# Order of squares, weight splits and weight loads in the value projection of a forgetting-attention kernel

**Profile.** How to read it: one execution, slowest core, us unless ns; L and a number is a source line. 1 busy time by engine, 2 the same in 40 slices (tenths; PEclk the granted TensorE clock), 3 DMA queues, 4 the chain that set the end, 5 groups by cost and what they waited for, 6 DMA issues and landing times.

```text
span 312.5 us, 4296 instructions; the slowest of 8 cores (306.4 to 312.5 us)
## 1 busy us (share of the span) xinstructions
PE 290.1 (93%) x1662; PEld 251.5 (80%) x1662; DVE 167.3 (54%) x287; ACT 144.6 (46%) x223; POOL 114.4 (37%) x69
## 2 busy tenths in 40 slices
PE   6799989987999999999999999999999997496995
PEld 6799989977999988887878888787878785283685
DVE  2447402453720374854466574745484879439773
ACT  3534633825411376834526262543425354555580
POOL 3000000092300235454281909185635447334630
PEclk9999999997999999999999999999999999867699
DMA  6999297128154159362223222224221126897201
GB/s 128 309 323 307 76 263 255 50 72 248 69 180 164 69 149 319 122 250 76 92 69 101 69 102 68 103 76 160 70 79 68 64 67 200 279 287 248 72 3 67
DMA packets 15703, 45.12 MB, mean 144 GB/s; under 512 B 1969, under 2 KB 2865, under 8 KB 15682
## 3 DMA queue, kind: packets, MB, share of 16 engines
q1 hardware_dynamic: 15394, 44.58, 44.5%
q10 hardware_dynamic: 288, 0.26, 0.3%
HBM read 44.25 MB, written 0.59 MB: 143 GB/s over the span
## 4 chain that ended last, share of the span: by engine, by line
PE 73%; DMA 10%; DVE 7%; ACT 5%; issue 3%; POOL 1%; SPq 0%; ACTq 0%; DVEq 0%
PE ps L592 40%; PE ps L531 20%; DMA wraw<-w_units 10%; PE ps L661 4%; PE ps L627 2%; PE ps L641 2%; PE ps L619 1%; PE ps L647 1%; DVE sz L1016 1%; DVE kt_ L851 1%; POOL xh L477 1%; PE ps L676 1%; DVE wsp L851 1%; ACT lp L724 1%; DVE ps L974 1%
## 5 line engine op out<-in xcount | busy, mean ns | idle before, releaser
L592 PE MATMUL ps<-xh,wsp 128*128 128x512 f32 x224 | 81.3, 413 | 0.0
L592 PEld LDWEIGHTS ps<-xh,wsp 128*128 128x128 f32 x224 | 42.2, 188 | 10.9 <-issue 2.5
L531 PE MATMUL ps<-wsp,xh 128*128 128x336 f32 (+2 forms) x192 | 46.6, 328 | 3.7 <-DVE xl L868 3.7
L592 PE MATMUL ps<-xl,wsp 128*128 128x512 f32 x112 | 44.1, 394 | 0.0
L477 POOL TENSOR_TENSOR wsp<-wraw,wsp 128x1024 fp32r<-128x1024 f32 (+1 forms) x10 | 22.8, 2275 | 58.3 <-ACT wsp L700 58.3
L531 PEld LDWEIGHTS ps<-wsp,xh 128*128 128x128 f32 x192 | 34.1, 193 | 4.2 <-DVE xl L868 2.3
L531 PE MATMUL ps<-wsp,xl 128*128 128x336 f32 (+2 forms) x96 | 31.3, 326 | 0.0
L477 POOL TENSOR_TENSOR pt<-wraw,pt 128x768 fp32r<-128x768 f32 (+1 forms) x2 | 6.2, 3096 | 68.1 <-ACT pt L700 68.1
L807 ACT ACTIVATE lp<-lp,nmax 128x512 f32<-128x512 f32 x16 | 11.2, 724 | 40.3 <-DVE nmax L995 40.3
L592 PEld LDWEIGHTS ps<-xl,wsp 128*128 128x128 f32 x112 | 21.2, 190 | 2.9
L974 DVE TENSOR_TENSOR ps<-ps,rstd_b 128x512 f32<-128x512 f32 x16 | 11.1, 694 | 22.8 <-PE ps L592 22.8
(11 more groups left out here) (189 smaller groups left out, 600.9 us busy)
## 6 DMA issues: line engine op xcount, KB each, us to landing
wraw<-w_units SPq DMA_DIRECT2D x30, 512.0 KB, 4.6
cb<-scratch SPq DMA_DIRECT2D x8, 512.0 KB, 4.2
v<-x_t SPq DMA_DIRECT2D x7, 512.0 KB, 14.5
v<-w_units SPq DMA_DIRECT2D x5, 512.0 KB, 6.2
lp<-x_n SPq DMA_DIRECT2D x4, 512.0 KB, 9.4
cb<-x_n SPq DMA_DIRECT2D x4, 512.0 KB, 11.0
cb<-scratch SPq DMA_DIRECT2D x16, 128.0 KB, 2.9
wraw<-w_units SPq DMA_DIRECT2D x4, 384.0 KB, 7.2
```

What stands on the lines that cost most here:

```text
L531: m = mm(ps[:, t, 0:w], (xh, xl)[S_HALF[e]][:, k, t * P:(t + 1) * P], w_split(u, M_HALF[e])[:, k % 2 * w:(k % 2 + 1) * w], start=(k == 0 a ...
L592: i = mm(ps[:, bank, 0:rhs.shape[-1]], lhs, rhs, start=(first and e == 0 and kind != "G"), stop=(last and e == MMS - 1))
```

**Starting point.**

| | before |
|---|---|
| median of 3 runs | 312.89 us (311.03 to 316.13) |
| profiled execution, its own time | 314.32 us |
| its span, on the slowest core (core 5) | 312.5 us (cores: 306.4 to 312.5) |
| TensorE matmul busy | 290.1 us (93%) |
| VectorE, ScalarE, GpSimd busy | 167.3, 144.6, 114.4 us |
| mean granted TensorE clock, core 5 | 0.967 |
| chain of waits | TensorE 73%, DMA 10%, VectorE 7%, ScalarE 5%, issue 3% |

**Task.**

```python
h = rmsnorm(x, ln_pre)                       # x * rsqrt(mean(x*x) + eps) * g
q, k, v, z, fl = split(h @ w_in)             # 4 x 1024 columns and 16 forget logits
cum = cumsum(log_sigmoid(fl + b_f), axis=tokens)
logits = q @ k.T * 64**-0.5 + cum[t] - cum[s]      # causal
o = softmax(logits) @ v                      # per head
y = (o * silu(z)) @ w_out
x1 = x + rmsnorm(y, ln_post)
out = x1 + (p @ ple_w_proj) * sigmoid(x1 @ ple_w_gate + ple_b_gate)
```

**Change tried.** ScalarE squares rows 0 to 3 after the split of unit 4 and before those of units 5 and 6, and rows 4 to 7 before the split of unit 7. SyncE requests unit 7 right behind units 5 and 6, ahead of rows 4 to 7 and of the core's own rows; the rest keeps its order. With KK = 4, STAGES = 4, TT = 8 and EARLY_END = 7:

```diff
             load_unit(4)
             for t in range(STAGES):
                 load_rows(t)
-            load_unit(5)
-            load_unit(6)
+            for u in range(KK + 1, 2 * KK):
+                load_unit(u)
             for t in range(STAGES, TT):
                 load_rows(t)
             sp.dma_start(xq_first[:], xq).then_inc(xq_in, 16)
             sp.dma_start(xq_raw[:].rearrange("p (k n) -> p k n", k=KT), xq_t).then_inc(xq_t_in, 16)
             sp.dma_start(bf[:], f_bias).then_inc(bf_in, 16)
-            for u in range(7, FIRST_Q):
+            for u in range(2 * KK, FIRST_Q):
                 load_unit(u)
...
-            for u in range(KK, EARLY_END):
-                split_hi(u)
+            split_hi(KK)
             for t in range(STAGES):
                 square_rows(t)
+            for u in range(KK + 1, EARLY_END):
+                split_hi(u)
...
                 if c == 0:
+                    for t in range(STAGES, TT):
+                        square_rows(t)
                     for u in range(EARLY_END, 2 * KK):
                         split_hi(u)
-                    for t in range(STAGES, TT):
-                        square_rows(t)
                     act.wait_ge(xq_in, 16)
```

**Forecast.** TensorE was taken to carry the time between 20 and 74 us, busy except for two gaps. Gaps of 1.2 and 3.6 us plus 1.4 us of clock sum to 6.2 us: 312.9 to 306.7 us, range 304.5 to 310 us.

**Outcome.** Run time went down by 0.71%.

The kernel after takes 310.83 us (median of 20 runs, 309.09 to 313.07), the kernel before in the same comparison 313.76 us (20 runs). The ratio is 0.9929, with a 95% interval of 0.9909 to 0.9948: 0.7% faster, some 2.2 us, where 6.2 us were forecast, and outside the range of 304.5 to 310 us. The ratio leaves out a few runs, such as one of 338.78 us, in which cores of a die ran slower at a lower clock, so it is not that of the two medians.

The account below looks back on a forecast made before the run.

Parts of the forecast that it names:

- The first gap, 1.2 us: TensorE idle at the second value chunk's opening, PSUM bank 0 undrained; early squares let ScalarE drain in time, gain 1.2 us.
- The second gap, 3.6 us: TensorE idle before the transposes, awaiting ScalarE's bank 0 drain of chunk one; series starts near 40 us, whole 3.6 us goes.
- 1.4 us would come back from the clock: After the second gap TensorE was granted 0.50 for 2 us, 0.80 for the next 2; without it 1.4 us returns.
- Later stages move along: Stages after the gaps are ordered by TensorE's progress, so they should move along; the range allows late stages giving some back.
- 1.2 + 3.6 + 1.4 = 6.2, and 312.9 - 6.2 = 306.7 us: Sum of both gaps and the clock term, 6.2 us, subtracted from the whole kernel's 312.9 us, giving 306.7 us.
- The rival, rows and units queueing against each other until TensorE starves, 315 us: Row three lands after 39 us on the slowest core, chunk one's splits hold TensorE, clock falls: 315 us; no separate chance.

**Why the prediction was wrong in its size.**

**The first gap, 1.2 us, would go because the squares use the time in which ScalarE waits for weights.** Right where it was: the squares ran early (from 26.4 to 31.8 us on core 2), and no core waits for a drain at that place. But of 16 core executions of the kernel before that were traced only one had this gap of 1.19 us and one 0.16 us.

**The second gap, 3.6 us, would go because the series that ends in unit 11's split starts earlier.** The mechanism was right on the core that was read: unit 7's split moved from 51.99 us to 43.63 us, unit 11's from 71.09 to 60.70 us, where it waits for TensorE as foreseen, and the transposes follow without idle time. Only the start of the series was forecast too early, near 40 us: four squares ended at 43.6 us ahead of it. As unit 11's split then waited 6.19 us for TensorE, that cost nothing. No core of the kernel after waits before the transposes. ScalarE's order is enough for it: with that alone the kernel took 0.9899 of the time before, beside 0.9888 for the whole change on the same chip.

**1.4 us would come back from the clock, which had fallen to its lower level behind the gap.** Right for that core: the third chunk took 33.67 instead of 35.20 us, 1.5 us. But in that trace only the two cores with gaps of 3.59 and 4.54 us lost clock there; behind 3.06 us and less it stayed at 1.00. In a second trace only the core with 4.69 us did.

**Later stages move along.** Right: the slowest core of before had its V projection done 6.5 us earlier and was done 6.4 us earlier (so near to 6.2 us in part by luck: it started 1.7 us later in the second execution, and a pause of 2.0 us was missing there). With a gap of 4.09 us put back on every core, the cores of one die took 6.3 us longer, 4.1 for the gap and 2.2 for what followed it, and the mean of three such dies was 6.2 us higher. Nor is anything given back: behind the V projection the 8 cores took 203.8 and 204.5 us in the two traces of the kernel before, and 204.4, 203.9 and 204.3 us in three of the kernel after. Only the chip told of at the end of this section may be an exception.

**1.2 + 3.6 + 1.4 = 6.2, and 312.9 - 6.2 = 306.7 us.** This step failed. It took the terms of one core, the slowest, and subtracted them from a time that is the maximum of eight. The page shows the core on which everything of the kind had come together; of the others two had no gap. Over two traces of the kernel before, the gap was 0 to 4.69 us and 1.8 us in the mean of 16; with the low clock behind it 2.2 us (the second chunk's end to the third's took 36.8 us in the mean, and 34.5 us without a gap). The mean span of the cores fell by about that: 1.8 us on one chip (308.9 to 307.1) and 2.0 us on another (308.4 to 306.4). The slowest core fell by somewhat more, 2.6 us (312.0 to 309.4) and 3.6 us (311.4 to 307.9) in the mean of the same runs, and not by 6.4 us, since without the gap another core sets it. The main cause of the measured 0.7% is thus: a wait that was worth 6.4 us on the core that was read and some 2 us on the mean one was taken away, and the time went from the core with the longest wait to the next slowest.

A bound could be read from the trace of before. Core 0 had no gap, hence nothing to gain, and had a span of 309.4 us. The profiled execution took 1.8 us more than its longest span (314.32 and 312.5 us), so 309.4 + 1.8 = 311.2 us was, by estimate, the least that this execution could have become. It is no floor for the kernel, as the cores run differently in other executions: the kernel after takes 310.8 us, and 12 of its 20 runs lie below 311.2 us. But 306.7 us could be seen to be out of reach.

What sets the slowest core now is known from one trace only. On core 2 of the kernel after TensorE starts its work at 8.68 us, at the late end, and the third chunk ends 1.3 us behind the mean of the cores; behind it the core loses another 0.4 us. Its window from 10 to 14 us and that of core 4, which started at 8.77 us (the granted clock stands behind the busy times), and then matmuls of the first chunk on core 2 and, behind the dots, on core 4:

```profile
10.00:14.00 4.00, 4.00 (x16) 4.00 (x15) 1.46 (x2) 0.96 (x1) 0.00 (x0) 0.50 1.01 302
10.00:14.00 4.00, 4.00 (x17) 4.00 (x17) 1.72 (x3) 1.96 (x2) 0.00 (x0) 1.00 1.00 311
...
12.18 0.76 PE L531 MATMUL ps<-wsp,xh 128*128 128x336 f32 x2
13.86 0.76 PE L531 MATMUL ps<-wsp,xh 128*128 128x336 f32 x2
14.65 0.47 PE L531 MATMUL ps<-wsp,xh 128*128 128x336 f32 x2
...
12.27 0.76 PE L531 MATMUL ps<-wsp,xh 128*128 128x336 f32 x2
13.78 0.47 PE L531 MATMUL ps<-wsp,xh 128*128 128x336 f32 x2
```

The granted clock reads 0.50 on one and 1.00 on the other, yet 16 and 17 matmuls ran in the same 4 us, a pair in 0.76 us on both: in this first stretch the column's 1.00 can't be trusted, the durations can. They turn to 0.47 us at 14.6 us on core 2 and at 13.8 us on core 4, after some 20 and some 16 slow matmuls. The Trainium skill, page "TensorE: Matmul & The Clock Gate", section "Part 1: The HAM clock gate (the "warmup" mystery)", calls the number of slow matmuls at a kernel's start run-variable; these rows agree. The mean clock of a core holds that error of the column: 7 us recorded at 0.50 lower it by 0.011, which is as much as the 0.965 of the slowest core differs from the 0.975 of all cores over 20 runs of the kernel after. So how much of the slowest core's time is due to its clock stays open.

**The rival, rows and units queueing against each other until TensorE starves, 315 us,** did not come: the last of the four early squares ended at 31.8 us on core 2, 6 us before the first drain, and at 32.8 us or earlier on every core.

Open is why one of the three chips on which experiments ran showed no gain for half of the change. ScalarE's order alone was at 0.9991 there and the early request of unit 7 alone at 1.0007, both without a gap in their traces, while with 24 instead of 6 warm-up matmuls the old and the new order still differed by 1.75 us. On that chip the clock fell to 0.81 to 0.96 between 18 and 30 us and to 0.84 to 0.92 between 110 and 125 us. With the early request alone it fell further: in its trace four cores had 0.89 to 0.95 between 40 and 66 us, where the three other traces of that chip have 1.00, and over its compared runs the mean clock was 0.955, against 0.960 for the kernel before; 0.005 of 310 us is an estimated 1.6 us. With ScalarE's order alone the mean clock was 0.959, an estimated 0.4 us, so most of its missing gain stays unexplained. Behind the V projection the 8 cores there took 205.3 us in the one trace of the old order and 205.9 to 206.3 us in the three others. That the clock ate the gain was not tested, and the whole change alone was not run there. That the early request alone is worth the same as ScalarE's order is argued from its trace only.

**What to carry to other kernels.**

Where the metric is the slowest of several cores, read a wait on all of them before pricing it: its mean tells what the average core gains, and the span of the slowest core that lacks the wait, plus what the time holds beyond the longest span, is a bound for that execution. Other executions scatter around it, here by 1 to 2 us, but a forecast far below it, as 306.7 us was here, needs a reason. A wait whose two sides run by different loads differs from core to core and from run to run, and the page of the slowest core tends to show a bad case, by selection: the two slowest cores that were traced had gaps of 3.59 and 4.69 us, the mean of all 16 was 1.8 us. Work that an in-order engine can do while it waits for a load belongs ahead of that load's consumer; here that order alone brought the whole gain, because requests further down the queue waited for the same work.

**What the runs showed of the hardware.**

- Behind gaps of one kind the clock did not always fall: after 3.06 us before the transposes it stayed at 1.00, after 3.59 us it was 0.50 for two microseconds, while on another chip it had fallen after 2.44 and 2.65 us (the transposes took 1.68 and 1.87 us instead of the 1.03 us behind a gap at full clock), and with 4.09 us on all cores the low clock, with the 0.16 us of lost overlap, cost 1.7 to 2.9 us per core.
- At the start of a kernel the granted clock of a trace can't be trusted: it read 0.50 on core 2 and 1.00 on core 4 from 10 to 14 us, while their matmuls took the same 0.76 us a pair.
- A third level of the clock, 0.81, was granted to a fully busy TensorE: on all 8 cores of one chip for parts of 18 to 30 us (0.81 on core 4 from 24 to 30 us). The Trainium skill, page "TensorE: Matmul & The Clock Gate", section "Seeing it yourself", tells of a peak-current limiter that takes a die to 13/16 of the clock once three of its cores run dense matmuls. 13/16 is 0.81, so the level agrees; that it then holds while the load lasts does not agree with these traces, where the clock was back at 1.00 from 40 to 66 us on all cores in three of the four traces, with TensorE as busy as before. On another chip two cores of a die had 0.81 from 100 to 240 us while the other two had 1.00.
- Warm-up matmuls got faster as they went: 12 instructions took 2.93 us, 48 took 6.99 to 8.37 us.
